# Row sums of squares on ScalarE from x's own rows, in place of VectorE additions and TensorE products

## The diff under test

ScalarE no longer squares the half chunks of xT. It loads x's own rows, 128 tokens by 1024 features, into a buffer of two (x_nat), with DMAs that it issues itself, and squares each in place with a row sum into row_ss. The first two loads are issued after half chunk 5; each square then issues the load two ahead. Two squares stand between the half chunks (after 11 and 13), three behind the last half chunk, and three behind the rounding of w_iq. VectorE's additions and TensorE's eight products and its wait for ms_ready are dropped; VectorE makes rtmp from row_ss after the eighth square, and the load of a half chunk of xT no longer waits for squares. The diff, without the lines that only declare or place tiles and semaphores:

```diff
@@ sync engine, loads of xT @@
                     if i >= 8:
                         sp.wait_ge(hT_ready, pieces(i - 8))
-                        sp.wait_ge(x_squared, i - 7)
@@ tensor engine, first stage @@
-                    if k == K - 2 and t == T - 1:
-                        pe.wait_ge(ms_ready, 1)
...
-                    if k == K - 2 and t == T // 2 - 1:
-
-                        pe.wait_ge(sq_added, 2 * K)
-                        for u in range(T):
-                            last = mm(bank[T - 1][:, SSC + u:SSC + u + 1], sq_sum[:, tiles(u)], ones[:, :], start=False, stop=(u == T - 1),
-                                      skip_group_check=True)
-                        last.then_inc(ss_made, 1)
@@ scalar engine @@
-            for i in range(2 * K):
+            def load_rows(t):
+
+                if t >= 2:
+                    act.wait_ge(x_squared, t - 1)
+                act.dma_start(x_nat[:, t % 2, :], d["x"][tiles(t), :]).then_inc(xn_in[t % 2], 16)
+
+            def square_rows(t):
+
+                act.wait_ge(xn_in[t % 2], 16 * (t // 2 + 1))
+                run(x_nat[:, t % 2, :], x_nat[:, t % 2, :], ACT.Square, accum_out=row_ss[:, t:t + 1]).then_inc(x_squared, 1)
+                if t + 2 < T:
+                    load_rows(t + 2)
+
+            for i in range(2, 2 * K):
                 k, cols = i // 2, slice(512 * (i % 2), 512 * (i % 2) + 512)
-                if k:
-                    act.wait_ge(xT_in[i % 8], 16 if i < 10 else 32)
-                    run(hT_hi[:, k, cols], x_raw[:, i % 8, :], ACT.Copy, scale=norm_g[:, k:k + 1]).then_inc(hi_ready, 1)
-                if i >= 4:
-                    act.wait_ge(sq_added, i - 1)
-                run(sq_sum[:, cols] if k == 0 else x_sq[:, i % 2, :], x_raw[:, i % 8, :], ACT.Square).then_inc(x_squared, 1)
-
+                act.wait_ge(xT_in[i % 8], 16 if i < 10 else 32)
+                run(hT_hi[:, k, cols], x_raw[:, i % 8, :], ACT.Copy, scale=norm_g[:, k:k + 1]).then_inc(hi_ready, 1)
+                if i == 5:
+                    load_rows(0)
+                    load_rows(1)
+                if i in (11, 13):
+                    square_rows(i // 2 - 5)
+            for t in range(2, 5):
+                square_rows(t)
             act.wait_ge(iq_in, 16)
             act.wait_ge(hT_ready, len(PIECES))
-            act.wait_ge(sq_added, 2 * K)
             run(flat(wiq_hi[:, :, :]), flat(w_iq[:, :, :]), ACT.Copy).then_inc(wiq_rounded, 1)
+            for t in range(5, T):
+                square_rows(t)
@@ vector engine @@
-            for i in range(2 * K):
+            for i in range(2, 2 * K):
                 k, half = i // 2, i % 2
                 cols = slice(512 * half, 512 * half + 512)
-                if k:
-                    dve.wait_ge(hi_ready, pieces(i))
-
-                    vec.scalar_tensor_tensor(out=hT_lo[:, k, cols], in0=x_raw[:, i % 8, :], scalar=norm_g[:, k:k + 1],
-                                             in1=hT_hi[:, k, cols].bitcast(F32), op0=ALU.mult, op1=ALU.subtract).then_inc(hT_ready, 1)
-                dve.wait_ge(x_squared, i + 1)
-                if k == 0:
-                    dve.sem_inc(sq_added, 1)
-                else:
-                    dve.wait_ge(sq_added, i - 1)
-                    vec.tensor_tensor(sq_sum[:, cols], sq_sum[:, cols], x_sq[:, i % 2, :], ALU.add).then_inc(sq_added, 1)
+                dve.wait_ge(hi_ready, pieces(i))
+                vec.scalar_tensor_tensor(out=hT_lo[:, k, cols], in0=x_raw[:, i % 8, :], scalar=norm_g[:, k:k + 1],
+                                         in1=hT_hi[:, k, cols].bitcast(F32), op0=ALU.mult, op1=ALU.subtract).then_inc(hT_ready, 1)
             dve.wait_ge(wiq_rounded, 1)
             vec.tensor_tensor(flat(wiq_lo[:, :, :]), flat(w_iq[:, :, :]), flat(wiq_hi[:, :, :]).bitcast(F32), ALU.subtract).then_inc(wiq_split, 1)
 
-            dve.wait_ge(ss_made, 1)
-            vec.tensor_scalar(rtmp[:, :], bank[T - 1][:, SSC:SSC + T], 1.0 / D, EPS, ALU.mult, ALU.add).then_inc(ms_ready, 1)
+            dve.wait_ge(x_squared, T)
+            vec.tensor_scalar(rtmp[:, :], row_ss[:, :], 1.0 / D, EPS, ALU.mult, ALU.add).then_inc(ms_ready, 1)
```

More of the change, by code:

```diff
@@ L73 @@
 WARM = 5
-SSC = 480
 OUT_PARTS = [(0, 512), (512, 768), (768, D)]
@@ L118, in program @@
         neghalf = sb("neghalf", [P, T * HEADS])
-        ones = sb("ones", [P, 1])
+        row_ss = sb("row_ss", [P, T])
         rtmp = sb("rtmp", [P, T])
@@ L176, in program @@
                ("a_tok", [P, T, WA], F32, ATOK),
-               ("x_raw", [P, 8, 512], F32, XS), ("x_sq", [P, 2, 512], F32, XS + 16384), ("sq_sum", [P, S], F32, XS + 20480),
+               ("x_raw", [P, 8, 512], F32, XS), ("x_nat", [P, 2, D], F32, XS + 16384),
                ("nl", [P, T, GKW], F32, NL), ("gk", [P, T, GKW], F32, GKT)])
@@ L218, in program @@
         (w_aq, hT_own, hT_hi, hT_lo, wa_hi, wa_lo, wg_hi, wg_lo, wv_hi, wv_lo, raw, w_iq, wiq_hi, wiq_lo, ikT, iqT, relus_late,
-         a_tok, x_raw, x_sq, sq_sum, nl, gk, v_tok, kT, q_tok, qT, nlp, pscale, scores, relus, ggT,
+         a_tok, x_raw, x_nat, nl, gk, v_tok, kT, q_tok, qT, nlp, pscale, scores, relus, ggT,
          iq_tok, ksq, ksq_late, sp_r, gate, xu_first, xu_mid, xu_last, ed, qs, ks, kd7, wpd, band, eb, enb,
@@ L224, in program @@
                 "w_aq hT_own hT_hi hT_lo wa_hi wa_lo wg_hi wg_lo wv_hi wv_lo raw w_iq wiq_hi wiq_lo ikT iqT relus_late a_tok "
-                "x_raw x_sq sq_sum nl gk v_tok kT q_tok qT nlp pscale scores relus ggT iq_tok ksq ksq_late sp_r "
+                "x_raw x_nat nl gk v_tok kT q_tok qT nlp pscale scores relus ggT iq_tok ksq ksq_late sp_r "
                 "gate xu_first xu_mid xu_last ed qs ks kd7 wpd band eb enb ed7 pg_tok u_halo pooledT att "
@@ L256, in program @@
         hi_ready, hT_ready, w_ready, own_rounded = (sem(n) for n in ("hi_ready", "hT_ready", "w_ready", "own_rounded"))
-        x_squared, sq_added, ss_made, ms_ready, rstd_ready = (sem(n) for n in ("x_squared", "sq_added", "ss_made", "ms_ready", "rstd_ready"))
+        x_squared, ms_ready, rstd_ready = (sem(n) for n in ("x_squared", "ms_ready", "rstd_ready"))
+        xn_in = [sem(f"xn_in{i}") for i in range(2)]
         a_made, a_kept, b_made, b_kept, iq_made, iq_kept = (
@@ L1074, in _ @@
             vec = nc.vector
-            vec.memset(ones[:, :], 1.0)
             vec.memset(flat(nl[:, 0:2, :])[:, 0:256], 0.0).then_inc(warm_ready, 1)
```

## The computation

```python
def rms_norm(x, gain):
    xf = x.astype(jnp.float32)
    y = xf * lax.rsqrt(jnp.mean(xf * xf, axis=-1, keepdims=True) + EPS)
    return (y * gain.astype(jnp.float32)).astype(x.dtype)

def hybrid_layer(x, norm_g, w_in, ...):
    h = rms_norm(x, norm_g)
    proj = h @ w_in
    (aq, ak, av, az, iq, ik, iw, pu, pz, gq, gk, gv, gg, gz) = split_columns(proj)
    ...   # sparse attention with an indexer, pooling mixer, gated linear attention
    y = jnp.concatenate([ya, yb, yc], axis=-1) @ w_out
    return x + y
```

## The kernel as it stood

| what | us |
|---|---|
| time, median of 3 runs | 220.02 (219.98 to 220.19) |
| the profiled execution, its own time | 219.73 |
| its span on the slowest core, first to last instruction | 218.0 |
| spans of the eight cores | 217.2 to 218.0 |
| TensorE busy | 209.3 (96%) |
| VectorE busy | 150.6 (69%) |
| GpSimd busy | 118.6 (54%) |
| ScalarE busy | 103.7 (48%) |
| bytes moved by DMA | 31.28 MB, mean 143 GB/s |

### One profiled run, no edit

One profiled execution on the slowest core, in us unless ns is written; L12 is line 12 of the kernel. 1 busy time (PEld: TensorE's weight loads), 2 busy tenths in 40 slices (PEclk: granted clock), 3 DMA queues, 4 the chain that ended last, 5 costly groups with the idle time before them and its releaser, 6 DMA issues.

```text
span 218.0 us, 3771 instructions; the slowest of 8 cores (217.2 to 218.0 us)
## 1 busy us (share of the span) xinstructions
PE 209.3 (96%) x1393; PEld 178.5 (82%) x1393; DVE 150.6 (69%) x308; ACT 103.7 (48%) x196; POOL 118.6 (54%) x121
## 2 busy tenths in 40 slices
PE   7989999999999999899999999999999999999994
PEld 5878888978687989799988899898878879987541
DVE  2299999657789999999999999994237372222102
ACT  5494484343545498553638437666082505220100
POOL 0289929578808299999989648796901000000200
PEclk9999999999999999999999999999999999999999
DMA  5899797304682315341343434236799999130002
GB/s 135 204 334 276 205 293 203 81 9 102 140 260 73 80 45 145 88 128 51 99 130 114 144 103 125 63 101 120 241 171 254 327 293 350 57 93 6 0 0 96
DMA packets 16434, 31.28 MB, mean 143 GB/s; under 512 B 2336, under 2 KB 8608, under 8 KB 16160
## 3 DMA queue, kind: packets, MB, share of 16 engines
q1 hardware_dynamic: 16272, 31.04, 50.4%
q10 hardware_dynamic: 144, 0.00, 0.0%
HBM read 30.51 MB, written 0.52 MB: 142 GB/s over the span
## 4 chain that ended last, share of the span: by engine, by line
PE 53%; DVE 17%; POOL 16%; issue 6%; DMA 3%; ACT 2%; SPq 1%; DVEq 0%; ACTq 0%; POOLq 0%
PE ps L410 8%; PE ps L745 8%; DVE sq_sum L1098 7%; PE ps L412 7%; PE ps L411 7%; POOL own_lo L1335 7%; PE ps L819 6%; POOL rk L1361 4%; DMA x_raw<-in_xT 3%; PE ps L640 3%; PE ps L726 3%; PE ps L710 2%; DVE relus L1150 2%; POOL nl L1366 2%; POOL nl L1375 2%
## 5 line engine op out<-in xcount | busy, mean ns | idle before, releaser
L1335 POOL TENSOR_TENSOR own_lo<-raw,own_hi 128x512 fp32r<-128x512 f32 (+2 forms) x32 | 43.2, 1366 | 10.5 <-ACT own_hi L901 10.0
L1150 DVE TENSOR_SCALAR_CACHE_REDUCE relus<-scores,cand 128x1024 uint8<-128x1024 f32 x32 | 40.6, 1269 | 0.0
L901 ACT ACTIVATE own_hi<-raw 128x512 fp32r<-128x512 f32 (+2 forms) x32 | 18.7, 592 | 17.5 <-DMA raw<-in_w_own 8.9
L410 PE MATMUL ps<-wa_hi,hT_hi 128*128 128x468 f32 x64 | 24.7, 387 | 1.0 <-DVE hT_lo L1091 0.6
L411 PE MATMUL ps<-wa_lo,hT_hi 128*128 128x468 f32 x64 | 24.3, 380 | 0.0
L412 PE MATMUL ps<-wa_hi,hT_lo 128*128 128x468 f32 x64 | 24.1, 376 | 0.0
L1434 POOL TENSOR_SCALAR gtmp<-gss 128x4 f32<-128x4 f32 x1 | 0.2, 193 | 40.2 <-ACT osq L1065 40.2
L410 PE MATMUL ps<-wg_hi,hT_hi 128*128 128x288 f32 x64 | 20.6, 322 | 0.3
L410 PE MATMUL ps<-wv_hi,hT_hi 128*128 128x288 f32 x64 | 18.9, 296 | 0.5 <-PE ps L412 0.3
L411 PE MATMUL ps<-wg_lo,hT_hi 128*128 128x288 f32 x64 | 18.9, 295 | 0.0
L411 PE MATMUL ps<-wv_lo,hT_hi 128*128 128x288 f32 x64 | 18.9, 295 | 0.0
(11 more groups left out here) (232 smaller groups left out, 523.1 us busy)
## 6 DMA issues: line engine op xcount, KB each, us to landing
raw<-in_w_own SPq DMA_DIRECT2D x16, 256.0 KB, 2.8
wo<-in_w_out SPq DMA_DIRECT2D x8, 512.0 KB, 8.6
x_raw<-in_xT SPq DMA_DIRECT2D x14, 256.0 KB, 5.6
xu_first<-in_x SPq DMA_DIRECT2D x8, 256.0 KB, 6.7
raw<-in_w_a SPq DMA_DIRECT2D x8, 234.0 KB, 5.0
raw<-in_w_own SPq DMA_DIRECT2D x8, 224.0 KB, 2.9
w_aq<-in_w_own SPq DMA_DIRECT2D x2, 768.0 KB, 8.2
raw<-in_w_gv SPq DMA_DIRECT2D x8, 192.0 KB, 2.5
```

Source lines behind the costliest of these rows:

```text
L410: mm(out, a_hi, b_hi, start=start, stop=False, **more)
L901: run(own_hi[m % RING][:, 0:own_width(m)], raw[:, i % RAW, 0:own_width(m)], ACT.Copy).then_inc(own_rounded, 1)
L1150: link(vec.tensor_scalar(out=seen[:, 0:S], in0=scores[:, :], scalar1=threshold, scalar2=None, op0=op, op1=ALU.add, accum_out=cnt[:, :]))
L1335: gp.tensor_tensor(own_lo[m % RING][:, 0:width], raw[:, own_at(m) % RAW, 0:width], own_hi[m % RING][:, 0:width].bitcast(F32), ALU.subtract ...
```

## Expected

TensorE was taken as nearly full, with late row scales delaying the index queries from 47.9 to 50.3 us despite 2.3 us saved; about 2 us lost after absorption gave 222.0 us, range 218.5 to 224.8, slower at 0.68.

## On the chip

Slower: a run takes 4.8% more time than it did.

| | before | after |
|---|---|---|
| time, median of 4 runs each, us | 220.0 (219.82 to 220.19) | 230.44 (229.98 to 231.18) |
| the profiled execution, us | 219.73 | 231.18 |
| its span on the slowest core, us | 218.0 | 229.5 |
| granted TensorE clock, cores | 0.998 to 1.000 | 0.970 to 0.977 |
| VectorE busy, us | 150.6 | 135.0 |

The change made the kernel slower, by a ratio of 1.0478 (95% interval 1.0448 to 1.0507), or 10.4 us. The page of the kernel after, parts 2 and 6: its slices are 5.74 us long and answer to the earlier trace rows.

The account below looks back on a forecast made before the run.

Parts of the forecast that it names:

- TensorE's saving: First stage: without sixteen row products (1.86 us) and the rtmp wait (0.46 us), TensorE reaches the index queries 2.3 us earlier.
- The last rows land near 46 to 48 us: Row loads of x: the last rows land then, ahead of some w_g chunks, while everything lands near 50 us.
- the forecast rate: DMA transfers in the first stage: about 300 GB/s, for 10.7 MB left after 14 us, taking 36 us.
- The forecast's second sum: Two-deep row buffers: 8.6 us per 512 KB load, three pairs after about 24 us, said to give the same landing.
- the forecast's own 1, 1.8 and 0.6 us: Behind the last landing: one square, then rtmp and GpSimd's power up to the first a_tok, then emptying the first bank.
- the first sum: Bytes still to move after 14 us: 6.5 + 4.2 = 10.7 MB, 36 us at about 300 GB/s, all landed near 50 us.
- Some is absorbed in the short gaps behind: Behind the index queries: of their 2.4 us later start, short gaps take up some, leaving about 2 us lost.
- The strongest way to the other side: Rows land by 42 us because 4 KB rows move faster; the whole 2.3 us stays, 217.7 us; faster given 0.24.

## Review

### Why the prediction had the direction right and the size wrong

**The main cause.** The change puts 4.2 MB of row loads into the first 53 us, in which the DMA engines were 70 to over 90% busy from 11 to 38 us even before the change, and rstd, which TensorE needs to get its first bank back, waits for them. With only two of the eight loads, all squares kept, the kernel took 218.15 us; with the kernel before and the eight loads added, their data unused, it took 228.96 against 219.91 us. So six more row loads, and the waiting for them, turn a gain of 1.8 us into a loss of 10.4, and the transfers cost 9.0 us even where nothing uses them.

**TensorE's saving, said to be 2.3 us: right in kind.** The products against a column of ones and the wait behind them are gone; where no wait replaced them, with two row loads in place of eight, 1.8 us showed (218.15 against 219.91 us; 1.3 to 2.2 by the interval). TensorE was forecast to reach the index queries at 45.6 us. On seven cores of the changed kernel it was there at 44.8 to 46.0, on the slowest at 48.1, and there it had to wait.

**"The last rows land near 46 to 48 us": the step that failed.** The forecast put the last landing there by a sum of bytes, from it rstd near 50 us and the start of the index queries near 50.3. The bytes went at the forecast rate: 12.3 MB had moved by 45.9 us, and the forecast of 13.6 MB by 50 us was at that pace. But it took the rows to be no later than the bulk, while each load from the third on was issued only after a square, and the last one at 49.20 us behind the rounding of w_iq. From 45 to 55 us the engines were about half busy (0.55 and 0.47) and ScalarE waited. The last row landed at 53.2 us on the slowest core (on the eight at 49.0 to 53.2), rstd came at 56.4 and the index queries started at 57.1. The forecast's second sum, over the two buffers, was said to give the same and does not: three landings of 8.6 us behind 24 us end at 49.8, which with the forecast's own 1, 1.8 and 0.6 us would have put the queries at 53.2. It also left out what stands between a landing and the next load. From the third load of the slowest chain (27.22 us) to the last landing 26.0 us passed, 20.2 in three landings (8.2, 8.0 and 4.0) and 5.8 in squares, issues and the rounding of w_iq. (In the first sum, too, 50 and 0.6 make 50.6 and not 50.3, which changes nothing.) The ring of two buffers is not the whole cause: with eight buffers and all loads issued at once the kernel still took 229.34 us, since xT and w_g then came late; with half the bytes through the same ring it took 226.46, a loss of 2.2 instead of 4.8% (by the medians 6.3 instead of 10.4 us). How much of the loss belongs to the bytes and how much to the serial steps can't be split, as they act on one another: full engines make each step long.

**The chain through GpSimd: not seen.** The prediction followed only the rows. GpSimd splits five chunks of the weights w_g ahead of rstd, and with the loads added to the kernel before its splits, waiting for late weights, held the start of rstd back from 44.2 (rtmp) to 52.2 us. In the changed kernel they cost nothing, as GpSimd was idle for 6.6 us before rstd. But a cure of the row chain meets them next: with eight buffers rtmp was made at 50.6 us and rstd begun at 52.9.

**The clock: a term left out.** After 9.0 us without work TensorE's granted clock was 0.50, so the 24 index-query products ran at 1.2 GHz and took 5.4 instead of 3.05 us on the slowest core, 2.4 us on top of the wait. Filled with full-size products the wait left the clock at 2.4 GHz on six of eight cores, and the queries took 3.1 to 3.2 us there; the kernel's time did not fall (231.57 us), with rstd 1.9 us later in that execution. The Trainium skill, "TensorE: Matmul & The Clock Gate", Part 1, says that the throttled state is the default and that activity releases it; this trace agrees, with 0.50 behind the wait and 1.00 before it.

**"Some is absorbed in the short gaps behind": wrong.** The forecast let 0.4 us of its 2.4 go this way. The first relu on the index scores started 11.55 us later (69.41 against 57.86) and the span ended 11.5 us later. The sum on the slowest core is 9.2 us of later start plus 2.4 us of clock. The forecast had about 2 us in all, 9.6 too few: 6.8 of these are the later start of the queries (57.1 and not 50.3), 2.4 the clock and 0.4 the absorption.

**The strongest way to the other side**, rows by 42 us and 217.7 us, did not come: no core of the changed kernel began the square of its last rows before 48.98 us.

That the loads came from ScalarE's queue did not set them apart from the rest: half chunks of xT, issued by SyncE, took 8.3 us to land where they had taken 5.6. The Trainium skill, "DMA: Bandwidth & Descriptors", section "Issuing engines are not separate DMA queues", states that all issuing engines share the same 16 DMA engines; this trace agrees.

### What to carry to other kernels

Before trading compute for a second read of the data, add up what the DMA engines must move before the moment at which the result is needed, and look at which streams stand in that queue; a stage whose matmuls are the limit can still have no room for 4 MB. A load issued behind the use of its predecessor pays one landing under load after another (here 8.2, 8.0 and 4.0 us), and it is the last one that counts. A wait that is put in front of TensorE can cost more than its length: here 9.0 us without work brought 2.4 us of slow clock.

### What the runs showed of the hardware

- TensorE's clock can fall while its records fill the time: with float32 products of 128x128 by 32 columns back to back (5.00 of 5.00 us busy) the granted clock was 0.50 from 50 to 60 us; with fp32r products of 468 columns on zero weights, back to back for 8.95 us, it stayed at 1.00 on all eight cores (45 to 55 us).
- The clock's fall behind a wait is not the same on all cores: behind gaps of 2.28 and 3.50 us it fell in the index queries on two cores, behind those of 2.97 and 3.11 us on two others it did not.
- The row sum of a ScalarE square brings a second instruction: behind a square of 128x1024 recorded from 26.06 to 27.11 us it ran from 27.01 to 27.19.
- A row load's landing did not shrink with its size where the DMA engines were half busy: 256 KB took 4.3 us at a DMA share of 0.53, 512 KB 4.0 us at 0.47 to 0.55.
